# The recurrence's 24 projection units as products of rounded parts, with the gates beside the third small projection

**Profiler page.** The page is one execution under the profiler, slowest core; times in us unless marked ns, Lnnn a source line. Parts: engine busy times, 40 slices in busy tenths (PEclk is TensorE's granted clock), DMA queues, the critical chain, the costliest instruction groups (busy, mean ns, idle before and its releaser), DMA issues.

```text
span 2345.1 us, 39463 instructions
## 1 busy us (share of the span) xinstructions
PE 2253.8 (96%) x15808; PEld 1665.8 (71%) x15808; DVE 1196.8 (51%) x1686; ACT 688.4 (29%) x1247; POOL 1213.3 (52%) x682
## 2 busy tenths in 40 slices
PE   6999999999999999999888998999999999999999
PEld 2446777788888754448885665667888777888887
DVE  7985854655530345664345435666225546555500
ACT  3125112434320224433333314772001232333200
POOL 0017987388887400000004435557878547877786
PEclk9999999999999999999999999999999999999999
DMA  8451533322222222120001232001224212332222
GB/s 324 150 203 37 217 142 108 112 99 92 95 99 98 83 88 72 63 75 4 5 4 38 90 131 68 2 2 63 99 91 140 80 56 81 99 98 94 94 99 98
DMA packets 62685, 216.50 MB, mean 92 GB/s; under 512 B 6866, under 2 KB 9051, under 8 KB 62547
## 3 DMA queue, kind: packets, MB, share of 16 engines
q1 hardware_dynamic: 50448, 179.81, 22.6%
q10 hardware_dynamic: 7906, 20.62, 2.4%
q0 software_dynamic: 4192, 14.06, 1.8%
HBM read 210.99 MB, written 9.76 MB: 94 GB/s over the span
## 4 chain that ended last, share of the span: by engine, by line
PE 75%; POOL 11%; issue 6%; DVE 6%; DMA 1%; ACT 1%; POOLq 0%; SPq 0%; ACTq 0%; DVEq 0%
PE banks L479 13%; PE banks L480 13%; PE banks L481 13%; PE banks L396 13%; POOL WH L432 5%; POOL WL_A L435 4%; PE banks L1809 3%; PE banks L1764 3%; PE banks L639 2%; PE banks L655 2%; PE banks L692 2%; PE banks L1405 1%; PE banks L821 1%; POOL BIG L778 1%; PE banks L521 1%
## 5 line engine op out<-in xcount | busy, mean ns | idle before, releaser
L432 POOL TENSOR_TENSOR WH<-W,ZERO 128x1024 fp32r<-128x1024 f32 x218 | 422.0, 1936 | 346.1 <-PE banks L481 279.3
L435 POOL TENSOR_TENSOR WL_A<-W,WH 128x1024 fp32r<-128x1024 f32 x162 | 407.9, 2518 | 12.8
L396 PE MATMUL banks<-H,W 128*128 128x512 f32 x688 | 301.4, 596 | 2.3 <-DVE H L584 1.2
L479 PE MATMUL banks<-HF,WH 128*128 128x512 f32 x704 | 275.9, 392 | 1.3 <-DVE HF L2692 1.3
L481 PE MATMUL banks<-HF,WL_A 128*128 128x512 f32 x704 | 273.9, 389 | 0.0
L480 PE MATMUL banks<-HF,WH 128*128 128x512 f32 x704 | 273.9, 389 | 0.0
L396 PEld LDWEIGHTS banks<-H,W 128*128 128x128 f32 x688 | 130.3, 191 | 170.0 <-issue 161.7
L469 POOL TENSOR_TENSOR WH<-W,ZERO 128x1024 fp32r<-128x1024 f32 x20 | 40.8, 2038 | 285.8 <-DVEq L380 204.4
L480 PE MATMUL banks<-HR,WH 128*128 128x512 f32 x416 | 166.4, 400 | 0.0
L479 PEld LDWEIGHTS banks<-HF,WH 128*128 128x128 f32 x704 | 132.2, 188 | 29.4 <-DVE HF L2692 1.7
L480 PEld LDWEIGHTS banks<-HF,WH 128*128 128x128 f32 x704 | 132.2, 188 | 27.7 <-issue 0.2
(11 more groups left out here) (444 smaller groups left out, 4628.9 us busy)
## 6 DMA issues: line engine op xcount, KB each, us to landing
W<-stream SPq DMA_DIRECT2D x312, 512.0 KB, 3.5
BIG<-stream ACTq DMA_DIRECT2D x30, 512.0 KB, 6.5
BIG<-stream SPq DMA_DIRECT2D x20, 512.0 KB, 6.7
bias_rows<-bias_lines POOLq DMA_DIRECT2D x1, 4096.0 KB, 20.8
BIG<-bias_rows POOLq DMA_DIRECT2D x1, 2816.0 KB, 14.1
X<-x_t SPq DMA_DIRECT2D x2, 1024.0 KB, 7.5
bias_rows<-bias_lines POOLq DMA_DIRECT2D x1, 2048.0 KB, 15.6
BIG<-bias_rows POOLq DMA_DIRECT2D x1, 2048.0 KB, 10.6
```

The costliest lines, as they stand in the source:

```text
L396: last = nc.tensor.matmul(bank, W[:, slot, (lo + k) * P:(lo + k + 1) * P], r, start=(k == 0), stop=(k == len(rhs) - 1))
L432: nc.gpsimd.tensor_tensor(WH[:, half, :], W[:, slot, :], ZERO[:, 0:1].to_broadcast([P, D]), ALU.add)\
L435: nc.gpsimd.tensor_tensor(WL[stage][half], W[:, slot, :], WH[:, half, :], ALU.subtract)\
L479: nc.tensor.matmul(out_ap, w_hi, hi, start=start, stop=False)
```

**Starting point.**

| | before |
|---|---|
| median of 3 runs | 2343.55 us |
| the profiled execution's own time | 2346.85 us |
| its span in the trace | 2345.1 us |
| TensorE (PE) busy | 2253.8 us, 96% |
| VectorE (DVE) busy | 1196.8 us, 51% |
| ScalarE (ACT) busy | 688.4 us, 29% |
| GpSimd (POOL) busy | 1213.3 us, 52% |
| share of PE on the chain that ended last | 75% |
| granted TensorE clock | 0.992 of full speed |

**Computes.**

```python
xn = rms_norm(h, norm_mix)
z_r, z_q, ..., z_g, z_m = split(xn @ w_in)
z = token_shift(z_r, mu)                       # z + (previous token's z - z) * mu
r, k, v, zw, za, zg = split(z)                 # r, k, v: 1024 columns each
w = -softplus(-(w0 + tanh(zw) @ w2)) - 0.5
a = sigmoid(a0 + za @ a2)
g = sigmoid(zg) @ g2
kk = k * k_k
kk = kk / max(sqrt(sum_head(kk * kk)), 1e-12)  # heads of 64
k = k * (1 + (a - 1) * k_a)
decay = exp(-exp(w))
y = rwkv7_scan(r, decay, k, v, -kk, kk * a)
bonus = sum_head(r * k * r_k) * v
...
gates = sigmoid(z_g)                           # 48 columns, for the sparse attention
```

**Change tried.**

- Each of the 24 `rkv` units becomes 24 products of parts. ScalarE writes the high part of a unit's weights (WR_HI, two places), VectorE subtracts it from W in place (WR_LO). Unit n's high part waits for unit n-2.
- The normed input H is split: ScalarE writes its high part into XR, which lies over the residual X; VectorE writes the low part RLO, and for j of 2 and above the low part is read from where H was (copied there by ScalarE in j = 0 and j = 1). The residual goes out to memory ahead of this and comes back after the preparation.
- The third small projection has 64 columns, and the gates' 48 are computed with it, eight pairs of products with 64 columns each; four small products turn the gates afterwards.
- The squared keys are summed by four products with 2 output columns each, the root and the reciprocal work on 8 columns, VectorE spreads them, and four products (`key_spread`, in the third unit) turn them back. The small products of tile j+1 stand ahead of the bonus sum of tile j.
- In a later stage, four pairs of low parts of Y are each taken one step later.

```diff
+
+
+        XR = nc.alloc_sbuf_tensor_at("XR", [P, DT, S], F32R, offset=x_at)
+        WR_LO = nc.alloc_sbuf_tensor_at("WR_LO", [P, W_SLOTS, D], F32R, offset=w_at)
+        WR_HI = [nc.alloc_sbuf_tensor_at(f"WR_HI{k}", [P, D], F32R, offset=at)[:, :] for k, at in enumerate((sq_at + 8 * S, st_at))]
         BANKS = ctx.enter_context(nc.psum_tensor("banks", [P, 8, S], F32))
         psum = [BANKS[:, b, :] for b in range(8)]
...
@@ -1185,8 +1196,8 @@
 
         def dve_y_low(dve, i):
 
-            if i < 4:
-                for k in (2 * i, 2 * i + 1):
+            if 1 <= i < 5:
+                for k in (2 * i - 2, 2 * i - 1):
                     dve.wait_ge(s_act, BASE["mix2"].act + k + 1)
                     nc.vector.tensor_tensor(YRP[1][k], YR[:, k, :], YRP[0][k], ALU.subtract).then_inc(s_dve, 1)
...
@@ -1506,9 +1517,14 @@
             act_root(act, PRE_R, 1)
             act_kv(act, 8)
             act_kv(act, 9)
+            act.dma_start(out_tiles, X[:]).then_inc(s_out, 16)
             act.wait_ge(o_z, DT + 10)
             act.wait_ge(s_kept, 32)
             act.dma_start(rows[3:5].rearrange("h p m -> p h m"), BIG[:, 20:22, :]).then_inc(s_kept, 16)
+            act.wait_ge(s_out, 16)
+            for k in range(DT):
+                act.wait_ge(g_h, DT + k + 1)
+                nc.scalar.activation(XR[:, k, :], H[:, k, :], ACT.Copy).then_inc(g_hi, 1)
 
         def dve_ffn1(dve):
             dve.wait_ge(g_root, MEM_NORM + 1)
@@ -1540,8 +1556,12 @@
                     dve.wait_ge(unit_done, U0["kv2"] + KV["kv2"])
                 dve_normed(k, prm("norm_mix", 0, 8)).then_inc(g_h, 1)
             nc.vector.tensor_copy(RROW, ST[DH:DH + 1, 0, :])
-
-
+            for k in range(DT):
+                dve.wait_ge(g_hi, DT + k + 1)
+                nc.vector.tensor_tensor(RLO[k], H[:, k, :], XR[:, k, :], ALU.subtract).then_inc(g_lo, 1)
+
+
+        out_tiles = out.rearrange("(k p) t -> p k t", p=P)
         h_tiles = [H[:, k, :] for k in range(DT)]
         h_lo = [HR[:, k, :] for k in range(DT)]
...
         RROW = LR[DH:DH + 1, 2, 0:S]
+        RLO = rlist((38, 39, 42, 43, 44, 45, 46, 47), "R_LO")
         RSQ, RS = tiles(51, 2), tiles(57, 2)
         YR = RT
...
@@ -2002,15 +2023,56 @@
 
 
         UK = U0["rkv"]
-        KEY_SUM_AT = 4
+        KEY_SUM_AT, KEY_SPREAD_AT = 4, 2
         EH = float(np.exp(-0.5))
 
         def pe_rprep(pe):
             lora = BASE["rlora"]
 
             def key_sum(j):
+
                 pe.wait_ge(e_sq, j + 1)
-                nc.tensor.matmul(psum[5][:, :], con("blk"), SQ[:, 0, :], start=True, stop=True).then_inc(e_ss, 1)
+                for b in range(S // P):
+                    last = nc.tensor.matmul(psum[5][:, 2 * b:2 * b + 2], SQ[:, 0, b * P:(b + 1) * P],
+                                            con("blk")[:, DH - 1:DH + 1], start=True, stop=True)
+                last.then_inc(e_ss, 1)
+
+            def key_spread(j):
+                pe.wait_ge(m_rec, j + 1)
+                for b in range(S // P):
+                    last = nc.tensor.matmul(psum[5][:, b * P:(b + 1) * P], TMP[7][:, b * P:(b + 1) * P], con("ident"),
+                                            start=True, stop=True)
+                last.then_inc(m_wide, 1)
+
+            def gates_turned():
+                pe.wait_ge(s_act, lora.act + 5)
+                for t in range(S // P):
+                    last = nc.tensor.matmul(psum[7][:, 48 * t:48 * t + 48], ZL[64:128, 2, t * P:(t + 1) * P],
+                                            con("ident", 48, 64, 128, 64), start=True, stop=True)
+                last.then_inc(v_tr, 1)
+
+            def unit(j, q):
+                n = 3 * j + q
+                slot = (UK + n) % W_SLOTS
+                lo = RLO if j < 2 else h_lo
+                pe.wait_ge(n_lo, n + 1)
+                if n == 0:
+                    pe.wait_ge(g_lo, 2 * DT)
+                if n == 6:
+                    pe.wait_ge(g_hi, 3 * DT)
+                for k in range(DT):
+                    beside(j, q, k)
+                    at = slice(k * P, (k + 1) * P)
+                    nc.tensor.matmul(psum[q][:, :], WR_HI[n % 2][:, at], XR[:, k, :], start=(k == 0), stop=False)
+                    nc.tensor.matmul(psum[q][:, :], WR_HI[n % 2][:, at], lo[k], start=False, stop=False)
+                    last = nc.tensor.matmul(psum[q][:, :], WR_LO[:, slot, at], XR[:, k, :], start=False, stop=(k == DT - 1))
+                return last
+
+            def beside(j, q, k):
+                if q == 1 and k == KEY_SUM_AT:
+                    key_sum(j)
+                if q == 2 and k == KEY_SPREAD_AT:
+                    key_spread(j)
 
             def small(j):
                 if j:
@@ -2023,20 +2085,33 @@
                                  stop=True).then_inc(e_log, 1)
 
             for j in range(DT):
-                if j:
-                    small(j)
                 for q in range(3):
                     if j:
                         pe.wait_ge(e_shift, 3 * j - 2 + q)
                     elif q == 0:
                         pe.wait_ge(s_ev, lora.ev + 3)
-                    pe_unit(pe, "rkv", 0, 3 * j + q, 0, 0, h_tiles, psum[q][:, :], None,
-                            ready=(lambda k: key_sum(j) if k == KEY_SUM_AT else None) if q == 1 else None)\
-                        .then_inc(unit_done, 1)
+                    unit(j, q).then_inc(unit_done, 1)
                     if j == q == 0:
                         small(0)
+                        gates_turned()
+                if j + 1 < DT:
+                    small(j + 1)
                 pe.wait_ge(e_rp, j + 1)
                 nc.tensor.matmul(psum[6][:, :], con("blk"), SQ[:, 1, :], start=True, stop=True).then_inc(e_bs, 1)
+
+        def act_weights_high(act, n):
+            slot = (UK + n) % W_SLOTS
+            act.wait_ge(w_full[slot], 16 * ((UK + n) // W_SLOTS + 1))
+            if n < 2:
+                act.wait_ge(g_lo, DT + 1)
+            else:
+                act.wait_ge(unit_done, UK + n - 1)
+            nc.scalar.activation(WR_HI[n % 2], W[:, slot, :], ACT.Copy).then_inc(n_hi, 1)
+
+        def dve_weights_low(dve, n):
+            slot = (UK + n) % W_SLOTS
+            dve.wait_ge(n_hi, n + 1)
+            nc.vector.tensor_tensor(WR_LO[:, slot, :], W[:, slot, :], WR_HI[n % 2], ALU.subtract).then_inc(n_lo, 1)
 
...
+
+            def input_low(k):
+                act.wait_ge(g_lo, DT + k + 1)
+                nc.scalar.activation(h_lo[k], RLO[k], ACT.Copy).then_inc(g_hi, 1)
 
             for j in range(DT):
                 if j == 0:
@@ -2056,16 +2135,29 @@
                 nc.scalar.activation(a, psum[4][:, :], ACT.Sigmoid, bias=prm("a0", j)).then_inc(e_sig, 1)
                 if j:
                     kept(j, 0, KT)
+                act_weights_high(act, 3 * j + 2)
                 act.wait_ge(e_kk, j + 1)
                 nc.scalar.activation(SQ[:, 0, :], TMP[5], ACT.Square).then_inc(e_sq, 1)
                 act.wait_ge(e_ss, j + 1)
-                nc.scalar.activation(TMP[7], psum[5][:, :], ACT.Sqrt).then_inc(e_root, 1)
+                nc.scalar.activation(SM[:, 0:8], psum[5][:, 0:8], ACT.Sqrt).then_inc(e_root, 1)
                 act.wait_ge(e_scan, j + 1)
                 nc.scalar.activation(rt, cs, ACT.Exp, scale=-EH).then_inc(e_dec, 1)
                 nc.scalar.activation(ex, ex, ACT.Exp, scale=-EH).then_inc(e_dec, 1)
                 nc.scalar.activation(TMP[6], cs, ACT.Exp, scale=EH).then_inc(e_dec, 1)
+                if j == 1:
+                    for k in range(4, DT):
+                        input_low(k)
                 kept(j, 1, RT)
+                if j + 1 < DT:
+                    act_weights_high(act, 3 * j + 3)
                 kept(j, 2, RV)
+                if j + 1 < DT:
+                    act_weights_high(act, 3 * j + 4)
+                if j == 0:
+                    for k in range(4):
+                        input_low(k)
+                    act.wait_ge(v_tr, 5)
+                    nc.scalar.activation(GT[:, :, :].rearrange("p t h -> p (t h)"), psum[7][:, 0:4 * 48], ACT.Copy)
 
         def dve_rprep(dve, steps):
...
                 V.tensor_scalar(kk, k, prm("kk", j), None, ALU.mult).then_inc(e_kk, 1)
+                dve_weights_low(dve, 3 * j + 2)
                 dve.wait_ge(e_sig, 2 * j + 2)
                 steps.link(dve, V.tensor_tensor_scan(cs, con("scan"), sw, 0.0, ALU.mult, ALU.add))
                 V.tensor_tensor(ex, cs, sw, ALU.subtract).then_inc(e_scan, 1)
@@ -2089,14 +2182,19 @@
                 steps.link(dve, V.tensor_scalar(k2, a, 1.0, prm("ka", j), ALU.subtract, ALU.mult))
                 steps.link(dve, V.scalar_tensor_tensor(k2, k2, 1.0, k, ALU.add, ALU.mult))
                 dve.wait_ge(e_root, j + 1)
-                steps.link(dve, V.tensor_scalar(nrm, nrm, 1e-12, None, ALU.max))
-                steps.link(dve, V.reciprocal(nrm, nrm))
-                dve.wait_ge(e_kk, j + 1)
```

(96 more changed lines are left out.)

**After the run.** The kernel now needs 1.3% less time.

The changed kernel takes 2315.63 us, the median of four runs (2312.97 to 2318.08), against 2344.34 us (2342.52 to 2347.13): a ratio of 0.9873, 95% interval 0.9857 to 0.9890. The prediction was 2316 us.

The account below looks back on a forecast made before the run. The prediction took TensorE to bound the preparation and summed 2343.5 - 27 (tiles) - 4 (head) + 3 (stalls) to about 2316 us, 80% between 2306 and 2330 us.

Parts of the forecast that it names:

- TensorE bounds the kernel where the change acts: In the preparation, TensorE was said to be busy for all of 25.00 us in 25, VectorE 14.8, ScalarE 10.7.
- The units as products of parts: In the tiles, each of 24 units was to fall from 6.86 to 5.39 us, removing 35 us.
- The key sum and the spread: On TensorE in the tiles, the narrow key sum and the spread were to add 8 us in all.
- Their chain from a unit's end to the spread and to the bonus sum fits with under 1 us to spare, so I charge 3 us of stalls: In each tile, ScalarE's and VectorE's work was to fit narrowly; 3 us charged, including extra low-input copies in tiles 0 and 1.
- VectorE's three subtractions a tile: On VectorE in each tile, three added subtractions of 1024 columns were to take about 1.3 us each.
- The strongest way to end slower: Subtractions over 2.5 us each, helpers' chain setting 25 us a tile, head 5 us late: 2360 us; slower given 0.04.
- At the head 3 to 5 us saved: At the small projections, 7.59 us of gate products go; about 2 us of keep and shift and 1 us of turning come.
- The residual's way out, just in time: At the head, the residual's move to memory must land before the split of H; expected just in time.
- The way back and the moved low parts cost nothing: After the preparation, the residual's return and the later stage's delayed low parts of Y were to cost nothing.

**Why the prediction was right, and where two of its terms were not.**

The change computes each product of the 24 plain f32 units as three products of rounded parts, turns the key sums around so that VectorE works on 8 columns, puts the next tile's small products ahead of the bonus sum, and computes the gates beside the third small projection. The forecast was 2316 us: 27 us less in the tiles, 4 us less at the head, 3 us more for stalls. The kernel takes 2315.63 us, and the rewritten stretch (from the first small projection to the first product of the recurrence) went from 219.73 to 191.06 us.

The main cause: TensorE's records filled the preparation before and fill it after but for 1.54 us at its start, and its stream for one of the eight tiles (from one bonus sum to the next) fell from 23.57 to 20.78 us, 22.3 us in all; the other 6.4 us came at the head, the small projections and the first unit. What made the stream shorter is the units' products of parts: 72 of them at 0.230 us in place of 48 records at 0.429, 4.0 us a tile. No run leaves them out and keeps the rest; this rests on the counts and distances in the two traces. What let the shorter stream run almost without waits is the rest of the change, and the runs show that it is not optional: with only the products of parts, the kernel took 2352.07 us, slower than before by a ratio of 1.0051 (1.0033 to 1.0069).

Point by point:

- "TensorE bounds the kernel where the change acts": right, 10.00 us busy in 10 before and after.
- The units as products of parts were to save 35 us: too much. A unit of parts takes 24 x 0.230 = 5.5 us, not 5.39, so about 32 us went. The rate of 0.225 us came from dividing a window by the number of records in it, and that number counts the records that hang over both edges. From start to start the records of that same stage are 0.227 us apart, and those of the new units 0.230 us (909.43 to 916.34 us, 30 steps).
- The key sum and the spread were to add 8 us on TensorE: nearly right. Put on the kernel before, the same key work costs 0.93 us a tile, 7.4 us in all. In the changed kernel what a tile holds beside its units grew by more, from 23.57 - 48 x 0.429 = 3.0 us to 20.78 - 72 x 0.230 = 4.2 us; the rest of that is a wait, and belongs to the next point.
- "Their chain from a unit's end to the spread and to the bonus sum fits with under 1 us to spare, so I charge 3 us of stalls" (the chain of ScalarE and VectorE): the size was about right, the place was not. The bonus sum's input came 1.0 us ahead and the spread's 0.7 us. The key sum is what waits: in seven of the eight tiles it starts 0.05 us after ScalarE has squared the keys and loses about 0.26 us, 1.8 us in all. With the keys on 512 columns, as before, the bonus sum waits 1.80 us a tile, and the kernel takes 2320.9 us though TensorE has less to do.
- VectorE's three subtractions a tile were to take about 1.3 us each: they took 1.22 us. The strongest way to end slower, with 2.5 us each, did not happen.
- "At the head 3 to 5 us saved": by the records it is 4.5 us, as from the first small projection to the first unit it was 28.06 us and is 22.54 us, and turning the gates costs 0.98 us later. The gates and the third projection did run side by side, 7.09 us for the two, and TensorE then idled 1.54 us. The prediction did not see a further 1.5 us: at the end of the kernel before's 48-column products the granted clock fell, to a mean of 0.72 over 4 us, so its first unit took 8.40 us in place of 6.86. None of the four profiled runs with the new small projections shows such a fall, and all four with the old ones do. How much this costs differs from run to run. With the same small projections and only the key work changed, the gate products and the first unit took 3.3 us longer still; and with the old small projections put back into the changed kernel its stretch is 9.3 us longer. The Trainium skill, "TensorE: Matmul & The Clock Gate", section "Why this matters for your kernels", says that products whose weights have fewer than 128 columns run concurrently when each lands in its own column group. The trace agrees: 32 records in 7.09 us, 0.22 us each, where a full-width f32 record takes 0.43.
- "The residual's way out, just in time": it landed at 829.6 us, and the last low part of H was split by 835.2 us, 9 us before the first unit of parts at 844.47. "The way back and the moved low parts cost nothing": together they did not, as behind the recurrence's first product the spans differ by 0.5 us (1299.0 and 1298.5 us).

So the mechanism was right, and that the sum was right to 1 us is partly luck, as its misses went against each other: the units gave 3 us less than forecast, against 1 us less of stalls, 0.6 us less of key work and 2 us more at the head.

Why the products of parts alone lose was not seen either; the expectation ahead of that run had it 8 us ahead of the kernel before. With the key work and the order put back but the new head kept it is 2347.03 us, a ratio of 1.0002: the bonus sum waits 2.86 us in nearly every tile, the granted clock averages 0.78 to 0.83 over the 10 us that hold the end of the wait, and a tile takes 24.98 us; with the old head too, the stretch is another 10.1 us longer. With the key work alone put back the wait is 1.80 us, the clock stays at 1.00 and a tile takes 21.68 us. The order put back alone costs 0.29 us a tile, since there is hardly a wait to hide. The Trainium skill, "TensorE: Matmul & The Clock Gate", section "HAM oscillation — how this bites in real kernels", tells of a loop whose every pass waits long enough for the array to go cold again, that is, to its lower clock. By that rule a wait that returns in each tile costs more than itself, and the trace agrees: 3.3 us for a wait longer by 1.06 us.

**What to carry to other kernels.**

When a bound engine's work is cut, first read how far ahead of their use the other engines' results come, for that slack is all that the cut may take; here work had to be added to the bound engine, 0.93 us a tile, so that the other engines' chain fits under the shorter stream. Put independent work of the bound engine where it would wait, and watch the granted clock there: past some length a wait slows what follows. Take rates from start to start, not from counts in a window. A busy share of 10.00 us in 10 does not rule out short waits: compare the start of an instruction with the end of what it reads.

**What the runs showed of the hardware.**

- A TensorE without idle time did not keep its clock here: during 64 back-to-back f32 records of 48 columns, with TensorE at 4.00 us busy in 4, the granted clock fell to 0.50 in the changed kernel with the old small projections, and at their end, to a mean of 0.72 over 4 us, in the kernel before. At 0.50, which is the 1.2 GHz level, the products of parts of the first unit started 0.43 us apart in place of 0.23. All four profiled runs with these products show a fall there, and none of the four without them. Why it came earlier in some runs than in the kernel before the traces don't tell.
- Idle gaps of 1.80 us in each tile left the clock at 1.00; with gaps of 2.86 us, in the run with the key work and the order put back, it was 0.50 right behind the gap (from 942 to 945 us, behind a gap that ends at 941.48 us).
- Products of parts were 0.227 us apart from 700 to 740 us and 0.230 us in the new units. No run isolates why.
